# The last three weight loads of a macaron decoder step, cut into pieces, and the stores of the states behind them

**Profiler page.** How to read it: one execution, slowest core, us unless ns; L and a number is a source line. 1 busy time by engine, 2 the same in 40 slices (tenths; PEclk the granted TensorE clock), 3 DMA queues, 4 the chain that set the end, 5 groups by cost and what they waited for, 6 DMA issues and landing times.

```text
span 470.3 us, 5687 instructions; the slowest of 8 cores (466.8 to 470.3 us)
## 1 busy us (share of the span) xinstructions
PE 370.9 (79%) x2252; PEld 182.7 (39%) x2252; DVE 62.5 (13%) x197; ACT 68.3 (15%) x185; POOL 14.7 (3%) x25
## 2 busy tenths in 40 slices
PE   3896988999996699997777777657776699575956
PEld 3622326899992353333222222213222433122312
DVE  1300101110158921000000100000001300000001
ACT  2100101200175242011110010000200111010201
POOL 1000000000023400000000000000000000000000
PEclk9999999999998769999988799998989679898899
DMA  8999999999999999999999999999999999999991
GB/s 244 310 341 341 337 351 331 341 348 343 347 340 343 347 339 341 326 349 343 346 344 340 333 346 346 343 343 350 341 350 344 344 348 340 344 344 337 343 331 68
DMA packets 12673, 156.25 MB, mean 332 GB/s; under 512 B 1452, under 2 KB 2220, under 8 KB 3432
## 3 DMA queue, kind: packets, MB, share of 16 engines
q1 hardware_dynamic: 11996, 154.92, 96.3%
q10 hardware_dynamic: 652, 0.98, 0.7%
HBM read 154.99 MB, written 0.91 MB: 331 GB/s over the span
## 4 chain that ended last, share of the span: by engine, by line
DMA 48%; PE 38%; issue 4%; DVE 3%; another core or an unknown queue 3%; ACT 3%; SPq 1%; DVEq 0%; ACTq 0%
DMA w_sb<-stream 48%; PE psum L724 17%; PE psum L696 8%; PE psum L669 7%; ACT hidden_room_sb L536 2%; DVE taps_sum_sb L1031 1%; PE psum L892 1%; PE psum L644 1%; SPq L381 1%; PE psum L710 0%; DVE taps_sum_sb L1026 0%; PE psum L823 0%; PE psum L793 0%; PE psum L788 0%
## 5 line engine op out<-in xcount | busy, mean ns | idle before, releaser
L724 PE MATMUL psum<-w_sb,norm_room_sb 128*64 128x512 f32 (+2 forms) x640 | 144.3, 598 | 42.0 <-DMA w_sb<-stream 36.6
L724 PEld LDWEIGHTS psum<-w_sb,norm_room_sb 128*64 128x64 f32 x640 | 49.6, 148 | 127.2 <-issue 123.6
L724 PE MATMUL psum<-w_sb,hidden_room_sb 128*64 128x512 f32 x260 | 65.4, 647 | 21.6 <-DMA w_sb<-stream 21.6
L669 PE MATMUL psum<-w_sb,norm_room_sb 128*32 128x512 f32 (+1 forms) x576 | 53.5, 522 | 9.1 <-DMA w_sb<-stream 9.0
L724 PEld LDWEIGHTS psum<-w_sb,hidden_room_sb 128*64 128x64 f32 x260 | 21.5, 148 | 62.1 <-issue 61.8
L696 PE MATMUL psum<-hidden_room_sb,w_sb 128*128 128x96 f32 x352 | 39.7, 275 | 0.0
L696 PEld LDWEIGHTS psum<-hidden_room_sb,w_sb 128*128 128x128 f32 x352 | 39.5, 192 | 0.4 <-issue 0.4
L669 PEld LDWEIGHTS psum<-w_sb,norm_room_sb 128*32 128x32 f32 x576 | 20.6, 109 | 40.7 <-issue 38.2
L1093 DVE SCALAR_TENSOR_TENSOR w_sb<-psum,r_sb,norm_room_sb 128x512 f32<-128x512 f32 (+1 forms) x9 | 6.4, 707 | 156.6 <-PE psum L724 121.9
L1031 DVE SCALAR_TENSOR_TENSOR taps_sum_sb<-ext_a_sb,par_sb,taps_sum_sb 128x80 f32<-128x80 f32 x58 | 19.5, 407 | 0.3 <-DVE taps_sum_sb L1031 0.3
L644 PE MATMUL psum<-x_room_sb,w_sb 128*128 128x96 f32 x96 | 13.3, 301 | 7.6 <-DVE x_room_sb L921 7.3
(11 more groups left out here) (101 smaller groups left out, 139.8 us busy)
## 6 DMA issues: line engine op xcount, KB each, us to landing
w_sb<-stream SPq DMA_DIRECT2D x72, 2048.0 KB, 48.7
w_sb<-stream SPq DMA_DIRECT2D x5, 512.0 KB, 45.2
w_sb<-stream SPq DMA_DIRECT2D x2, 256.0 KB, 41.0
x_gains_sb<-x_gains ACTq DMA_DIRECT2D x1, 404.0 KB, 5.7
new_c<-h_c_sb SPq DMA_DIRECT2D x1, 256.0 KB
new_a<-ext_a_sb SPq DMA_DIRECT2D x1, 220.0 KB
consts_sb<-consts ACTq DMA_DIRECT2D x1, 192.0 KB, 19.8
par_sb<-par ACTq DMA_DIRECT2D x1, 138.0 KB, 12.5
```

The source lines that it names most:

```text
L669: mm = pe.matmul(psum[s * GROUP:(s + 1) * GROUP, EARLY_BANK[t] + g, 0:2 * width], xn[:, k, g * GROUP:(g + 1) * GROUP], weights(c, at + 2 * ...
L724: mm = pe.matmul(psum[half_rows(h), b, 0:rhs[h].shape[-1]], lhs[h], rhs[h], start=start, stop=stop)
```

**Starting point.**

| what | value |
|---|---|
| median of 3 runs | 472.85 us (471.07 to 473.6) |
| the profiled execution | 471.85 us |
| its span on the slowest core (core 4) | 470.3 us |
| spans of the 8 cores | 466.8 to 470.3 us |
| TensorE matmul busy | 370.9 us (79%) |
| share of the weight stream's DMA in the chain that ended last | 48% |
| mean DMA rate | 332 GB/s |
| the 2 MB loads, median from issue to landing | 48.7 us |

**Reference program.**

```python
def swiglu(h, w_in, w_out):
    gate, up = jnp.split(h @ w_in, 2, axis=-1)
    return (jax.nn.silu(gate) * up) @ w_out
...
for l in range(DEPTH):                                   # DEPTH = 2, D_MODEL = 1024, D_FF = 2816, float32
    x = x + 0.5 * swiglu(rmsnorm(x, norm_g[l, 0]), ffn_w_in[l, 0], ffn_w_out[l, 0])
    h = rmsnorm(x, norm_g[l, 1])
    # layer 0: convolution mixer, returns its last 30 and 2 rows (states a, b)
    # layer 1: pooling mixer, returns the last 15 rows of h (state c)
    x = x + m
    x = x + 0.5 * swiglu(rmsnorm(x, norm_g[l, 2]), ffn_w_in[l, 1], ffn_w_out[l, 1])
y = rmsnorm(x, final_norm_g)
```

**Patch.** The last three loads (6 MB) are read as pieces: eleven of them 512 KB and the last two 256 KB each, where before this held for the last load alone (there are twelve 512 KB parts, TAIL_PIECES, and the last of them is halved). For each of the last six chunks TensorE waits for each half by itself. The wait for room in the ring stands ahead of the first piece of each load. SyncE issues the stores of the states only after it has seen the landing of the last two pieces.

```diff
-HALVED = CHUNKS - 2
+HALVED = CHUNKS - 6
...
-TAIL = LOADS - 1
-TAIL_AT = [CHUNK_AT[HALVED] + n for n in (0, HALF * 2, HALF * 4, HALF * 6, HALF * 7, HALF * 8)]
+TAIL_LOADS, TAIL_PIECES = 3, 12
+TAIL = LOADS - TAIL_LOADS
+TAIL_AT = [LOAD_AT[TAIL] + n * 2 * HALF for n in range(TAIL_PIECES)] + [CHUNK_AT[-1] - HALF, CHUNK_AT[-1]]
...
-            room(TAIL)
             for part in range(len(TAIL_AT) - 1):
-                fetch(TAIL_AT[part], TAIL_AT[part + 1]).then_inc(tail_landed[part], 16)
+                lo = TAIL_AT[part]
+                if lo in LOAD_AT:
+                    room(load_of(lo))
+                fetch(lo, TAIL_AT[part + 1]).then_inc(tail_landed[part], 16)
+            for part in range(LAST_PARTS):
+                sp.wait_ge(tail_landed[TAIL_PIECES - 1 + part], 16)
             sp.wait_ge(pair_done, A_PAIRS + KA)
             sp.wait_ge(ext_b_ready, 1)
             sp.dma_start(a["new_a"], ext_a[:, :, :]).then_inc(stored, 16)
...
                         if c == CHUNKS - 1 and s == 1:
                             for part in range(LAST_PARTS):
-                                pe.wait_ge(tail_landed[3 + part], 16)
+                                pe.wait_ge(tail_landed[TAIL_PIECES - 1 + part], 16)
```

**Estimate beforehand.** The weight stream was taken to bound the kernel's end. A gain of 1.5 to 2 us, less 0.5 us for short rows and 0 to 1 us for stores, was put at 1.3 us net: 471.5 us, 469.0 to 474.0 in 8 of 10 cases.

**Effect.** The kernel needs nearly the same time, 0.38% less.

The changed kernel takes 471.04 us (median of 18 runs, 470.23 to 471.8) against 472.89 us (18 runs) before, run beside it: ratio 0.9962, 95% interval 0.995 to 0.9973, 1.85 us less. A second series of both kernels gave 470.72 us (6 runs) against 473.32 us (23 runs): ratio 0.9931, interval 0.9907 to 0.9955, 2.6 us less by the medians. (A ratio with its interval comes from the single runs and differs a little from the quotient of the two medians.) The kernel before spread more in the first series: 1.01 us standard deviation over its 18 runs, against 0.39 us for the 18 of the changed kernel. In the second series the difference is small, 0.97 us (23 runs) against 0.80 us (6 runs).

The account below looks back on a forecast made before the run.

Parts of the forecast that it names:

- gross gain of 1.5 to 2 us: End of the matmuls: gain taken between 0.2 us and 3 us, before costs of short rows and stores.
- the stated 1.3 us: Whole kernel: net gain forecast after the costs of short rows and later stores, giving 471.5 us.
- the stream sets the pace: Kernel end: TensorE waits for each 2 MB weight load, which takes 6.5 us at 323 GB/s.
- 7.1 us of matmuls: TensorE behind the landing before 458.24 us: 6.23 + 0.88 us without a wait, the backlog to be cut.
- two bounds: Last landing: at 464.6 us, 0.2 us gained, or at 461 to 462 if the straggling engine catches up, 3 us gained.
- What is left behind the last piece: TensorE after the last landing: only some 0.5 us of matmuls remain.
- The price of the shorter rows: Last loads: 4 MB more in short rows cost a guessed 0.5 us.
- The price of the later stores: After the last landing: 606 KB of state stores, five issues of 0.4 to 0.7 us each, cost 0 to 1 us.
- the rival that y queues behind them: Output store queues behind state stores, with a late landing: about 474.5 us; no own chance, slower by over 0.5% 0.15.

**Why the prediction held, and which of its terms were off.**

**The main cause, outright.** The change makes the kernel faster because TensorE may start on each 512 KB of the last loads when it lands, and no longer has a block of some 7 us of matmuls waiting for one whole load. With the pieces read as in the change but TensorE waiting for whole 2 MB loads again, the kernel took 473.52 us, as slow as before (473.32); with the waits for single pieces and the stores in their old place it took 471.38; with both, 470.72. The gap from the last landing to the end of the matmuls, at the full clock on all 8 cores, was 1.5 to 2.2 us with whole loads waited for, and 0.79 to 0.84 us in the changed kernel. That is 1.0 us less on the mean core. The medians differ by more (473.52 against 471.04 and 470.72); the rest fits the lower clocks below, which stretch the block, but no run separates the two shares.

**The forecast** was 471.5 us, 0.3% less; measured were 471.04 us, 0.4% less, with an interval of 0.3 to 0.5%. A second series, all on one chip, gave 470.72 against 473.32 us, ratio 0.9931. So the direction was right, and the time lies in the range. That it came so near is partly luck. A gross gain of 1.5 to 2 us, less 0.5 us for the shorter rows and 0 to 1 us for the stores, is a net of 0 to 1.5 us with its middle at 0.75; the stated 1.3 us takes the stores at almost nothing. The costs hardly showed and the clock was not counted, and both leave more gain than that middle: 1.85 us were measured.

**What bounds the end.** The prediction said that the stream sets the pace and that behind the landing before 458.24 us in the profile before TensorE never waited again, so that 7.1 us of matmuls stood between that landing and the end. That held: where whole loads are waited for, the last load but one starts a block of 28 matmuls without a wait, and in the changed kernel each piece of these loads has a wait of its own.

**When the last piece lands.** It named two bounds, 6.5 us behind the load before it (a gain of 0.2 us) or 3 us earlier, and took a gross gain of 1.5 to 2 us between them. In the very profile that it was read from (the kernel before, slowest core), the last piece landed at 463.1 us, 5.0 us behind the load before it (458.1) and 2.2 us ahead of the end of the matmuls; the changed kernel has 5.1 us on its slowest core (458.4 to 463.5). With the 0.8 us left behind the last piece, that landing gives 1.4 us on that core, a little under the guess. The guess between the bounds was right in kind: the last 2 MB land faster than the 6.5 us of the steady stream, but a few of the 16 DMA engines, by their share, hold the last landing back. The Trainium skill, "DMA: Bandwidth & Descriptors", section "Why a DMA increments its semaphore by 16 and not by 1", says that a DMA's engines finish independently of each other and the semaphore counts them; the trace agrees, with 15% of the engines busy on the mean from 460 to 462 us and 6% from 462 to 464, while the last piece landed at 463.5.

**What is left behind the last piece.** Put at 0.5 us, measured 0.79 to 0.84 us at the full clock. A mis-sized term: 0.3 us.

**The price of the shorter rows.** Put at 0.5 us, a guess without a row behind it; rows of 4 KB instead of 16 KB for 4 MB more cost nothing that can be seen. The kernel that has them, and the later stores, but waits as before is 473.52 against 473.32 us, ratio 0.9993 (0.9975 to 1.0011), an interval that reaches up to 0.5 us more. The rate shows no price either: from 452 to 456 us the slowest core of the changed kernel moves 346 GB/s, with the pieces in flight. The Trainium skill, "DMA: Bandwidth & Descriptors", section "Specifications", gives 512 bytes as the smallest transfer for the full rate; the rate with rows of 4 KB agrees with it.

**The price of the later stores.** Put at 0 to 1 us, with the rival that y queues behind them. Little of it came: on the slowest core of the changed kernel the five issues ended at 465.96 us, 0.8 us before the store of y, and SyncE waited 2.0 us for y to land, against 1.8 us before. On the mean core the span ended 2.7 us after SyncE's store of y, against 2.5 us before; on one core of the second series it was 3.2 us. (The five stores are 628 KB and not 606: old_c is two of 22 KB.) With the stores moved alone the kernel took 473.04 us, ratio 0.9985 (0.9966 to 1.0005). How much of the difference between 1.85 us and the forecast 1.3 us is due to this term, to the last or to the clock, no run isolates.

**What the sum left out: the clock.** It took 7.1 us for the backlog, the value at a granted clock of 1.00 (the level of 2.4 GHz). In the run with only the stores moved, the slowest core had a granted clock of 0.81 from 458 to 464 us (between its two levels of 1.2 and 2.4 GHz), its 28 matmuls took 7.58 us instead of 6.23, and all that stood behind the landing took 8.6 us (457.70 to 466.33). Its matmuls ended 3.7 us behind the last landing, where the full clock gave 2.2; on a core whose clock was still at 0.50 (1.2 GHz) as the block began, behind a wait of 2.79 us, they ended 4.8 us behind it. A lower clock is paid in full where a backlog lies. With pieces of 512 KB it costs little: a piece is 1.08 us of matmuls at 0.81 (7.58 / 7) and 0.89 at 1.00 (6.23 / 7), both less than the 1.25 us between two landings at the end, so only what follows the last landing stretches, from 0.8 us to 1.2 us in the kernel with the pieces alone. Short waits may also be part of why the clock stays up: of 24 cores in the profiled executions that wait for whole loads, 15 had 0.50 at some time between 449 and 460 us, each at or just behind the end of a wait of 2.0 to 3.8 us, and of 24 that wait for pieces one, behind a wait of 1.76 us. That the low clocks make up the rest of the gain, and the wider spread of the kernel before in the first series (1.01 us against 0.39), is my reading; no run isolates it. The Trainium skill, "TensorE: Matmul & The Clock Gate", section "Seeing it yourself", names a limiter that takes a whole die to 13/16 of the 2.4 GHz clock. The level agrees, with 0.81 in the rows and 7.58 / 6.23 = 1.22 (16/13 is 1.23). The whole die does not: with only the stores moved, cores 4 and 5 had 0.81 from 460 to 462 us and cores 6 and 7 of the same die 1.00.

**Slowest and mean core.** Over the runs of the second series the mean of the 8 spans (first to last instruction of a core) fell from 470.2 to 468.1 us, and the distance from it to the slowest core from 2.0 to 1.2 us. About three quarters of the gain is had on every core; the rest is that an unlucky core no longer lies so far behind.

**What to carry to other kernels.**

Where a stream sets the pace and an engine uses it up in large loads, what stands behind the last landing is the work of the last waits, not of the last bytes: cut the loads before the last as well, until the work on one piece takes less time than its landing. Look for the last landing itself (the issue of the last load plus its time to landing) before you size the gain, since the gap from there to the end of the matmuls is all that such a change can win, and it is larger where the clock is low. And set one profiled execution beside the median of the runs first: here the trace of before was so quick a one that the two traces alone showed no gain.

**What the runs showed of the hardware that was not expected.**

The 16 DMA engines do not finish a long stream together. In the changed kernel's windows their share falls from 1.00 (452 to 456 us) through 0.59 and 0.15 to 0.06, at 228, 61 and 22 GB/s in the last three windows of 2 us. Together they move 0.62 MB, which the 346 GB/s of the steady stream would move in 1.8 us, and the last landing is at 463.5, 5.5 us behind 458: nearly 4 us in which a few engines finish and the others have nothing left.

The granted clock at the end of the kernel differs from run to run and from core to core, 0.81 on some and 1.00 on others in the same execution: in the execution with the stores alone moved, core 2 had 0.81 from 460 to 462 us and core 6 had 1.00. Cores of one die differ too: core 4 had 0.81 there, beside core 6. And where TensorE waits for whole loads of 2 MB, the clock can fall to 0.50 behind a wait of 2 to 4 us: of the 24 cores in the profiled executions with such waits (the kernel before, the stores alone moved, the pieces waited for as loads), 15 show 0.50 at some time between 449 and 460 us; of the 24 cores where it waits for pieces there (both profiled executions of the changed kernel and the one with the pieces alone), one does.
